# A hybrid decoder layer on eight cores: score matmuls in 64x64 tiles, a second buffer for the last conv tile, another buffer and load order in the last phase, the last store in two halves

### Which function is being tuned?

```python
x = x + 0.5 * swiglu_ffn(rmsnorm(x, ffn1_norm), ffn1_w_in, ffn1_w_out)      # D_FF = 2816
h = rmsnorm(x, mix_norm)                                                    # x: 4096 x 1024 a core
u_conv, q, k, v, g_conv, g_attn = jnp.split(h @ w_in, idx, axis=-1)
a = conformer_conv(u_conv, ...)         # GLU, depthwise conv of 31, layernorm, silu, projection
b = sliding_window_gqa(q, k, v, ...)    # 16 query heads on 4 kv heads of 64, window 128, bias, sinks
merged = jax.nn.sigmoid(g_conv) * a + jax.nn.sigmoid(g_attn) * b
x = x + merged @ w_out
x = x + 0.5 * swiglu_ffn(rmsnorm(x, ffn2_norm), ffn2_w_in, ffn2_w_out)
```

### What does the change do?

Five things change. The scores that a full 128 keys share (first loop of `scores`) are computed as two matmuls of 64 keys each in place of one of 128, so that all score matmuls have 64x64 weights. The conv result of the last tile (t = 7) gets a buffer of its own at offset 88, and its load is put at the top of step t = 7, in place of step t = 8. In phase c the four h tiles take the buffers hA[3], hA[1], hA[0], hA[2] in place of hA[1], hA[2], hA[3], hA[0]. The weights of phase c's second group of chunks, which are held until a given matmul of the first tile, are held until the last of its six chunks in place of the first chunk. The last 128 rows of the output are stored as two halves of 512 columns. The estimated cost of one pass of scores, which the scheduler uses, goes from 0.57 to 0.47.

```diff
--- before.py
+++ after.py
@@ -431,7 +431,7 @@
     xM = [buf("xM%d" % i, [0, 4, 108, 8, 12][i], [D], F32) for i in range(5)]
     wM = [buf("wM%d" % i, 8 + 4 * i, [KC, 256], BF16) for i in range(8)]
     wO = [buf("wO%d" % i, 40 + 4 * i, [2, D], BF16) for i in range(4)]
-    cact = buf("cact", 56, [KC, T], BF16)
+    cacts = [buf("cact%d" % i, [56, 88][i], [KC, T], BF16) for i in range(2)]
     mg = buf("mg", 64, [KC, T], BF16)
 
     sm = 214
@@ -570,7 +570,7 @@
         cnt = [0]
         slot_of = {}
         slots = list(range(NSLOT)) if first_norm else [0, 1, 5, 8, 9, 10, 4, 2, 3, 6, 7]
-        hs = hA if first_norm else [hA[1], hA[2], hA[3], hA[0]]
+        hs = hA if first_norm else [hA[3], hA[1], hA[0], hA[2]]
         hidr = Ring(hid if first_norm else [hid[2], hid[1], hid[0]])
         tfAr = Ring(tfA if first_norm else [tfA[2], tfA[3], tfA[0], tfA[1]])
         xnAr = Ring(xnA)
@@ -665,6 +665,11 @@
             for tb in range(4):
                 r0 = (4 * s + i) * T + tb * 128
                 xt = xb[4 * i + tb]
+                if xn_dst is None and (s, i, tb) == (1, 3, 3):
+                    for hf in range(2):
+                        c = slice(512 * hf, 512 * hf + 512)
+                        dma("sp", "x%d" % (12 + hf), x_dst[r0:r0 + 128, c], xt.t[:, c], [xt.v(c)], [(dst_tok, r0 // 128, hf)], 128 * D * 2)
+                    continue
                 dma("sp", "x%d" % (4 * i + tb), x_dst[r0:r0 + 128, :], xt.t[:], [xt.v()], [(dst_tok, r0 // 128)], 128 * D * 4)
                 if xn_dst is not None:
                     k = xnAr.n % 4
@@ -723,9 +728,9 @@
                     up(i, f0, f0 + 1, hd)
                     if s == 0 and q == 0:
                         load_x(0, i, [last[0]])
-                        if i == 0:
-                            hold = [last[0]]
                     up(i, f0 + 1, f1, hd, 1)
+                    if s == 0 and q == 0 and i == 0:
+                        hold = [last[0]]
                     if pend is not None:
                         pend()
 
@@ -973,8 +978,10 @@
                 out = []
                 for hf in range(lo, 2) if 0 in which else ():
                     for i in range(2):
-                        out.append((ps[:, bf(i), 256 * hf:256 * hf + 256], kn.t[64 * i:64 * i + 64, p, keys[hf], :],
-                                    qn.t[64 * i:64 * i + 64, 4 * p:4 * p + 4, q0 + 64 * hf:q0 + 64 * hf + 64], True, True))
+                        for r in range(2):
+                            out.append((ps[64 * r:64 * r + 64, bf(i), 256 * hf:256 * hf + 256],
+                                        kn.t[64 * i:64 * i + 64, p, keys[hf], 64 * r:64 * r + 64],
+                                        qn.t[64 * i:64 * i + 64, 4 * p:4 * p + 4, q0 + 64 * hf:q0 + 64 * hf + 64], True, True))
                 for i in range(2) if 1 in which else ():
                     for r in rows:
                         out.append((ps[64 * r:64 * r + 64, bf(2 + i), 0:256],
@@ -987,7 +994,7 @@
                 mm([PS(b4[0])], lambda f=scores: f([0]), kv + [qv], 0.33, tag="scores")
                 last_s = mm([PS(b4[1])], lambda f=scores: f([1]), kv + [qv], 0.33, tag="scores")
             else:
-                last_s = mm([PS(b4[0])], lambda f=scores: f([0, 1]), kv + [qv], 0.57, tag="scores")
+                last_s = mm([PS(b4[0])], lambda f=scores: f([0, 1]), kv + [qv], 0.47, tag="scores")
             e_, p_ = etr.next(), ptr.next()
             for i in range(2):
                 c = slice(256 * lo, T)
@@ -1035,7 +1042,7 @@
                     out=ov.ap, in0=v.ap, in1=dv.ap, op=ALU.mult), [PS(bo, hf), dv], [ov], 256, tag="o")
 
     def merge(t, fcs):
-        o = ob[t % 2]
+        o, cact = ob[t % 2], cacts[t == NT - 1]
         for fc in fcs:
             sgs = []
             for j in range(2):
@@ -1084,7 +1091,7 @@
         dma("pool", "wO%d" % j, wO[j].v().ap, wo_d[j].rearrange("p (k n) -> p k n", n=D), [], [wO[j].v()], 128 * 2048 * 4, after=[m_])
 
     def load_cact(t):
-        load_tr("cact", cact, cact_d, t * T, [("cact", t // 4, r) for r in range(16)], tag="cact")
+        load_tr("cact%d" % (t == NT - 1), cacts[t == NT - 1], cact_d, t * T, [("cact", t // 4, r) for r in range(16)], tag="cact")
 
     for j in range(2):
         load_m(j)
@@ -1099,8 +1106,10 @@
     for t in range(NT + 1):
         if 1 < t + 1 < NT:
             load_hm(t + 1)
-        if t > 1:
+        if 1 < t < NT:
             load_cact(t - 1)
+        if t == NT - 1:
+            load_cact(t)
         if t == NT - 1:
             for n in range(4):
                 att(t, n)
```

### Where does the old version spend its time?

The page is one execution under the profiler, slowest core; times in us unless marked ns, Lnnn a source line. Parts: engine busy times, 40 slices in busy tenths (PEclk is TensorE's granted clock), DMA queues, the critical chain, the costliest instruction groups (busy, mean ns, idle before and its releaser), DMA issues.

```text
span 3006.7 us, 43200 instructions; the slowest of 8 cores (2992.2 to 3006.7 us)
## 1 busy us (share of the span) xinstructions
PE 2947.8 (98%) x15416; PEld 1361.3 (45%) x15416; DVE 1243.7 (41%) x1815; ACT 828.6 (28%) x1503; POOL 737.5 (25%) x734
## 2 busy tenths in 40 slices
PE   6999999999999999999999999998999999999998
PEld 3444444444444545454444444443444444444443
DVE  4323345433345232756455555562333333223333
ACT  4111123211113222514766555542110111111110
POOL 3100012100003434487455554452000000000000
PEclk9999999999999999999999999999999999999999
DMA  7514149513137677967945554699442149332102
GB/s 183 87 30 71 31 107 249 111 23 59 17 98 203 154 167 169 227 126 212 198 134 131 146 149 145 166 224 201 137 73 43 22 84 226 77 64 36 18 1 112
DMA packets 330159, 353.67 MB, mean 118 GB/s; under 512 B 228320, under 2 KB 230368, under 8 KB 329952
## 3 DMA queue, kind: packets, MB, share of 16 engines
q1 hardware_dynamic: 294816, 252.30, 29.8%
q0 software_dynamic: 35136, 98.62, 20.7%
HBM read 294.27 MB, written 117.44 MB: 137 GB/s over the span
## 4 chain that ended last, share of the span: by engine, by line
PE 94%; DMA 3%; SPq 1%; ACT 1%; issue 1%; DVE 0%; POOL 0%; DVEq 0%; ACTq 0%; POOLq 0%
PE ps L480 94%; DMA x<-x 1%; DMA sg<-sig_s 1%; SPq L516 1%; DMA z_s<-zfm 1%; SPq L519 0%; DMA hB<-xn 0%; DMA wup<-w1u 0%; DMA zsh<-z_s 0%; ACT tfM L504 0%; DVE sg L1050 0%; ACT rs L504 0%; ACT sq L504 0%; POOL mg L1053 0%; DVE tfM L1026 0%
## 5 line engine op out<-in xcount | busy, mean ns | idle before, releaser
L480 PE MATMUL ps<-hA,wup 128*128 128x512 bf16 x5632 | 1229.5, 380 | 11.5 <-DVE sg L1050 9.9
L480 PEld LDWEIGHTS ps<-hA,wup 128*128 128x128 bf16 x5632 | 551.4, 98 | 679.4 <-issue 19.6
L647 DVE TENSOR_TENSOR hid<-ps,tfA 128x512 bf16<-128x512 f32 x346 | 238.8, 691 | 895.5 <-PE ps L480 878.9
L504 ACT ACTIVATE tfA<-ps 128x512 f32<-128x512 f32 x352 | 209.9, 597 | 1448.3 <-PE ps L480 1448.3
L480 PE MATMUL ps<-wdn,hid 128*128 128x512 bf16 x2768 | 604.9, 379 | 0.0
L661 DVE SCALAR_TENSOR_TENSOR x<-ps,x 128x512 f32<-128x512 f32 x512 | 351.6, 690 | 230.6 <-PE ps L480 230.3
L480 PEld LDWEIGHTS ps<-wdn,hid 128*128 128x128 bf16 x2768 | 270.9, 98 | 326.5
L480 PE MATMUL ps<-hB,wG 128*128 128x512 bf16 x1024 | 229.0, 379 | 0.3 <-DMA hB<-xn 0.3
L480 PE MATMUL ps<-hB,wS 128*128 128x512 bf16 x1024 | 224.4, 379 | 0.0
L504 ACT ACTIVATE tfB<-ps 128x512 f32<-128x512 f32 x192 | 112.0, 595 | 303.2 <-PE ps L480 279.8
L805 POOL TENSOR_TENSOR toep<-kk,cmask_t 128x1536 bf16<-128x1536 bf16 x64 | 174.4, 2747 | 58.8 <-PE ps L480 54.1
(11 more groups left out here) (82 smaller groups left out, 2006.7 us busy)
## 6 DMA issues: line engine op xcount, KB each, us to landing
x<-x SPq DMA_DIRECT2D x96, 512.0 KB, 7.7
sig_s<-tfB SPq DMA_DIRECT2D x128, 256.0 KB, 4.5
sg<-sig_s SPq DMA_DIRECT2D x128, 256.0 KB, 3.0
wup<-w1u POOLq DMA_DIRECT2D x44, 512.0 KB, 7.0
wup<-w2u POOLq DMA_DIRECT2D x44, 512.0 KB, 6.9
xM<-x SPq DMA_DIRECT2D x32, 512.0 KB, 5.4
x<-xM SPq DMA_DIRECT2D x32, 512.0 KB, 4.6
out<-x SPq DMA_DIRECT2D x32, 512.0 KB, 3.2
```

Of the source, the lines that this page charges most:

```text
L480: inst = e.matmul(o, l, r, start=st, stop=sp)
L504: return e.activation(**kw)
L647: dve(lambda e, v=PS(bb), tf=tf, hv=hv: e.tensor_tensor(out=hv.ap, in0=v.ap, in1=tf.t[:], op=ALU.mult), [PS(bb), tf.v()], [hv], T)
```

### How fast was the old version?

| | before |
|---|---|
| median of three runs (lowest to highest) | 3004.8 us (3001.68 to 3005.66) |
| profiled execution: its time, and its span on the slowest core (3) | 3008.23 us, 3006.7 us |
| spans of the other cores, profiled execution | 2992.2 (core 1) to 3005.9 us (core 2) |
| PE matmul busy, share of the span | 2947.8 us, 98% |
| DVE / ACT / POOL busy | 1243.7 / 828.6 / 737.5 us (41 / 28 / 25%) |
| chain that ended last | PE 94%, DMA 3% |
| granted TensorE clock, mean of core 3 | 0.997 |
| DMA | 118 GB/s mean |

### What was expected?

PE was taken to bound the kernel, busy for 98% of the span. Scores 4.5 + gate wait 6 + last store 1 = 11.5 us, from 3004.8 to about 2993 us, with a range of 2984 to 3002.

### Did it help?

The edit hardly moved the run time (-0.35%).

The changed kernel takes 2994.3 us (median) beside 3004.9 us for the kernel before in the same series: a ratio of 0.9965, 95% interval 0.995 to 0.998, or 10.6 us less.

What follows compares the result with a forecast made beforehand.

Steps and rivals of the forecast that it cites:

- The scores: Score passes on PE: three overlapping fours of 64x64 matmuls save about 0.08 us in each of 64, about 4.5 us.
- leaving the shape: End of each score pass on PE: about 0.1 us more, by estimate, after 0.39 us for twelve 64x64 matmuls.
- The wait for the gates: PE between attention and phase c: most of a 9.9 us wait for a gate product goes, about 6 us on the metric.
- The last store: End of the kernel: the last output store, half as large, lands perhaps 1 us earlier, of 3.2.
- The way to the other side: Reordered loads: second group's weights or an h tile some 25 us late, kernel takes 3018 us; slower given 0.05.

Runs made afterwards that it cites:

- the better loads alone: The changed kernel with the score matmuls and the scheduler's estimate of a pass put back, against the kernel before on the same chip: ratio 0.9956 (0.9933 to 0.998).

### Why was the prediction right?

**The main cause.** The kernel became 10.6 us faster (ratio 0.9965, 0.995 to 0.998) chiefly because the last conv tile, with a buffer of its own, is loaded a step earlier, so that the gates for the last merges no longer stand behind a third transposing load. Before, that load had to wait until the previous tile's conv result was read; then three transposing loads held the issuing queue for 20.7 us ahead of those gates, and PE waited up to 9.9 us at a time for them, on the cores that came last. Two of the loads are left now, for 11.6 us, and the longest such wait is 1.8 us. Three runs bear this out.

With the scores alone changed, the slowest core gained 2.3 ± 1.9 us; with the scores alone put back, it still gained 8.3 ± 1.0 us. With only the conv buffer and its old load place put back, it gained 1.9 ± 1.4 us on the same chip as the latter run, where the whole change gained 12.7 ± 1.4 us on another (each against the kernel before on its own chip). In the one profile of each kernel, PE's wait for gates and merges is 0.1 to 0.8 us a core with two transposing loads in a row and 1.7 to 5.4 us with three. Not all of the wait is the third load's: on the two latest cores the gates also took 22 us (median) from issue to landing before and 15 to 16 us after, and they land that fast with the conv buffer put back too (13.3 to 16.9 us over the cores). Which other change brings that is not shown; with the scores alone the slowest still take 22 us. Nor was the buffer tried apart from the earlier load, which needs it.

**The scores: right.** The prediction read from the trace that four 64x64 matmuls overlap (0.13 us for the four), took three such fours and 0.1 us for leaving the shape, and so 0.08 us less in each of 64 passes, 4.5 us in all. A pass fell from 0.56 to 0.45 us, and with the scores alone changed the mean of the cores fell by 4.0 ± 0.8 us. What the prediction called 0.1 us for leaving the shape is 0.45 - 3 x 0.13 = 0.06 us. Four 64x64 matmuls before another four took 0.13 us, and before a 128x128 one 1703.01 - 1702.80 = 0.21 us, in the kernel before (core 3):

```profile
1702.67 0.30 PE L480 MATMUL ps<-pt,vb 64*64 64x256 bf16 x4
1702.80 0.28 PE L480 MATMUL ps<-pt,ones 64*64 64x256 bf16 x4
1703.01 0.39 PE L480 MATMUL ps<-sq,bones 128*128 128x512 bf16 x1
```

The page TensorEngine Tiling (Array Packing) of the Trainium skill, Key Properties, says that a change of tiling mode drains TensorE; the trace agrees, with the 0.21 beside the 0.13 us above.

**The wait for the gates: right in kind, somewhat more than forecast, and one of three means.** The prediction expected most of the 9.9 us to go, worth 6 us on the metric because another core then ends last. With the scores put back, the rest of the change took 8.3 ± 1.0 us from the slowest core, of which the shorter last store is about 0.4 us. The prediction named three means together: the conv buffer, the h order and the later second weights. The first carries it. With the conv buffer put back, putting back the h order as well made the cores' mean no worse (-5.6 ± 0.8 beside -3.9 ± 0.6 us, on two chips). With the earlier release of the second weights put back, the longest gate wait was 2.8 us and the cores' mean rose by 1.8 ± 0.7 us, as much as the waits for an activation in the last phase (1.8 us a core) that came with it: a small part, and another wait than the one forecast.

**The last store: less than half the size.** 1 us was forecast; the end of the span came 0.4 us nearer to the last VectorE instruction (7.9 in place of 8.3 us, mean of the cores).

**What the prediction left out.** First, the clock. While PE stood idle in the wait of 9.9 us, the clock granted to TensorE fell from 1.00 to 0.50, that is from 2.4 to 1.2 GHz, and it was back at 1.00 only after PE had run again for several matmuls. The 16 matmuls after that wait took 6.28 us, where 16 of the same shape had taken 3.62 us at 1.00 before it, so the wait cost that core 9.9 + 2.7 = 12.6 us. Before the change the clock fell after such waits on six of the eight cores, and the matmuls that followed took 1.4 to 2.7 us longer; after it, the granted clock is 1.00 on every core in 2050:2130. So the loads had more to give than the waits show.

Second, the changed estimate of a score pass. It reorders PE's work, and a tile then takes 77.39 us where the scores alone gave 77.11 us; it stays at 77.39 us with the buffers or the second weights put back. In the timeline of the changed kernel PE now waits once a tile for the bias product of a pass:

```profile
1744.43 0.41 PE L480 MATMUL ps<-pt,vb 128*64 128x256 bf16 x4 [0.37 <-POOL pt L1008]
```

With the old estimate and the tiled scores no wait came back in every tile (three of the eight cores had one or two). That gives back 0.28 us a tile, under 2 us in six tiles. The way to the other side, a new stall of 25 us for late weights or an h tile, did not come: from 2130 us to the end PE waited for nothing before or after.

That the sum, 11.5 us, came within 1 us of the 10.6 us is in part luck: on the slowest core the tiles alone gave 2.3 ± 1.9 us where 4.5 were counted, the loads some 8 us where 6 were, and the store 0.4 us where 1 was.

### What carries over to other kernels?

When the metric is the slowest of several cores and PE is at 98%, look for waits that only the late cores show: here they were worth more on the metric (8.3 us with the store) than 4 us of PE time on all cores (2.3 ± 1.9 us). Count with such a wait what the granted clock costs behind it, here up to 2.7 us. Where one queue issues both bulk loads and small urgent ones, count the queue time that stands ahead of the urgent ones, and give a bulk load a buffer that is free a step earlier, so that it can leave that place. Judge small changes by the mean of the cores' spans beside the slowest, since the mean of the kernel before scattered by 1.8 us from execution to execution on one chip and its slowest core by 4.7 us.

### What was not expected of the hardware?

One transposing load of 512 x 1024 bf16 kept the issuing queue for 4.4 to 7.8 us in the rows above, where the store of a normalized block, 256 KB, took it 0.34 us (core 3 before, at 1979.74 us) and a load of gates, 256 KB, 0.6 to 2.7 us (2046.5 to 2050.9 us). And the cores of one chip, with the same program and each its own data, ended 16.0 us apart on the average before and 10.7 us apart after on one chip, and 11.1 us before and 7.7 us with the better loads alone on another: a good part of what looks like the cores' own scatter was the program's.
